# First modulation of a two-block transformer kernel: from 256-column tiles on two engines to eight 128-feature chunks on TensorE, woven into the products of the first four weight strips

## The edit

The shift and the scale of one chunk of 128 features are now made together, from one tile of two 128-column pieces of w_ada, all eight on TensorE. silu(c) is put in the first of 32 weight columns each (the other 31 are zero), and the eight matmuls of a chunk go in turn to four groups of 32 output rows. The chunk's sums are then turned to columns by a product with ones. In `begin`, the first four strips (before, three) are multiplied together chunk by chunk. Chunk k+1's modulation is multiplied ahead of chunk k's products, and turned after the first four of them. These strips are loaded and split in two halves. c is loaded as rows and turned on TensorE. x is turned tile by tile as its tiles land, its squares are summed by ScalarE on the untransposed tiles, and the small rows are loaded from ScalarE's queue instead of SyncE's. VectorE leaves out the five tiles. The core of the diff:

```diff
+        GROW = sb("GROW", [P, 2 * GEM], over=where["A_LO"] + 2048)
+        CWIDE = sb("CWIDE", [P, KC * 32], over=where["A_LO"] + 4096)
+        PBUF3 = sb("PBUF3", [P, KC * GEM], over=where["A_LO"] + 8192)
...
+        X_ORDER = (6, 7, 4, 5, 0, 1, 2, 3)
+        X_ACT = (0, 4, 6)
+
+        def first_tile(k):
+
+            if k < GEM_RING:
+                return GBUF[:, k * KC * GEM:(k + 1) * KC * GEM]
+            if k < GEM_RING + 3:
+                return PBUF[:, (k - GEM_RING) * KC * GEM:(k - GEM_RING + 1) * KC * GEM]
+            return PBUF3[:, :]
+
+        first_in = gem_in + pe_gem_in
+
+        def first_half(t, slot, half):
+
+            return t[:, slot * STRIP + half * STRIP // 2:slot * STRIP + (half + 1) * STRIP // 2]
+
+        def shift_and_scale(t, k):
+
+            return t[:, 0:2 * KC].rearrange("p (s k) -> p s k", s=2)[:, :, k:k + 1]
...
+            def load_chunk(k):
+
+                tile = first_tile(k).rearrange("p (k s n) -> p k s n", k=KC, s=2)
+                for i in range(2):
+                    sp.dma_start(tile[:, :, i, :], w_ada[:, :, i * D + k * P:i * D + (k + 1) * P]).then_inc(first_in[k], 16)
+
+            def load_halves(half):
+
+                for j in range(RING):
+                    src = w13[0][:, half * KC // 2:(half + 1) * KC // 2, j // 2 * P + j % 2 * FF:j // 2 * P + j % 2 * FF + P]
+                    sp.dma_start(first_half(RAW, j, half).rearrange("p (k n) -> p k n", k=KC // 2),
+                                 src).then_inc((first_raw, raw_in)[half][j], 16)
+
+            for i in range(TT):
+                sp.dma_start(XTOK[:, i * D:(i + 1) * D], a["x"][0, i * P:(i + 1) * P, :]).then_inc(x_in[i], 16)
+            load_chunk(0)
+            load_halves(0)
+            for k in range(1, 4):
+                load_chunk(k)
+            load_halves(1)
+            for k in range(4, KC):
+                load_chunk(k)
...
+            def begin(u0, hi, lo, each):
+
+                for k in range(KC):
+                    if k + 1 < KC:
+                        modulate(k + 1)
+                    if k == 0:
+                        pe.wait_ge(first_hi, RING)
+                    if k == KC // 2:
+                        pe.wait_ge(lo_ready, u0 + RING + RING)
+                    pe.wait_ge(each[0], each[1] + k + 1)
+                    at = [slice(s * STRIP + k * P, s * STRIP + (k + 1) * P) for s in range(RING)]
+                    for s, cut in enumerate(at):
+                        pe.matmul(bank[s][:, :], W_HI[:, cut], chunk(hi, k), start=k == 0, stop=False)
+                    if k + 1 < KC:
+                        turn_modulation(k + 1)
+                    if k == 0:
+                        pe.wait_ge(first_lo, RING)
+                    for s, cut in enumerate(at):
+                        pe.matmul(bank[s][:, :], W_LO[:, cut], chunk(hi, k), start=False, stop=False)
+                    pe.wait_ge(each[2], each[3] + k + 1)
+                    for s, cut in enumerate(at):
+                        mm = pe.matmul(bank[s][:, :], W_HI[:, cut], chunk(lo, k), start=False, stop=k == KC - 1)
+                        if k == KC - 1:
+                            mm.then_inc(strip_done, 1)
...
+            def modulate(k):
+
+                pe.wait_ge(first_in[k], 32)
+                tile = first_tile(k)
+                for i in range(KC):
+                    g = i % 4
+                    mm = pe.matmul(bank[6 + k % 2][32 * g:32 * g + 32, 0:GEM], CWIDE[:, 32 * i:32 * i + 32],
+                                   tile[:, i * GEM:(i + 1) * GEM], start=i < 4, stop=i >= 4)
+                mm.then_inc(gem_done, 1)
+
+            def turn_modulation(k):
+
+                pe.wait_ge(grow_ready, k + 1)
+                for i in range(2):
+                    at = k % 2 * GEM + i * P
+                    mm = pe.matmul(bank[5][:, i * KC + k:i * KC + k + 1], GROW[:, at:at + P], ONES[:, 0:1], start=True, stop=True)
+                mm.then_inc(mod_summed, 1)
...
+            pe.wait_ge(cond_in, 16 * 3)
+            pe.transpose(bank[3][:, 0:3 * KC], CROW[:, :], IDENT[0:3 * KC, 0:3 * KC]).then_inc(cond_turned, 1)
+            for t in range(TT):
+                pe.wait_ge(x_in[t], 16)
+                for k in X_ORDER:
+                    if t == 0 and k == 3:
+                        pe.wait_ge(cond_ready, 2)
+                    mm = pe.transpose(bank[k][:, t * P:(t + 1) * P], XTOK[:, t * D + k * P:t * D + (k + 1) * P], IDENT[:, :])
+                    if t == TT - 1:
+                        mm.then_inc(x_turned, 1)
+            pe.wait_ge(const_ready, 4)
+            pe.wait_ge(rows_in, 16 * 14)
+            pe.wait_ge(x_dve, 3)
+            for at, rows, n in ((16, ROWS1, V_ROWS), (128, ROWS2, M_CTX), (256, ROWS3, 2 * CK2)):
+                pe.transpose(bank[5][:, at:at + n], rows[:, :], IDENT[0:n, 0:n]).then_inc(cols_turned, 1)
+            pe.wait_ge(x_act, 1)
...
+            pe.wait_ge(cols_ready, 1)
+            turn_modulation(0)
+            pe.wait_ge(x_act, len(X_ACT))
+            pe.wait_ge(x_dve, KC - len(X_ACT))
+            keep_warm(4)
...
+                if u0 == U_FFN0:
+                    turn(0, u0, 0, split=1)
+                    with loop(act, chunks // 2 - 1) as it:
+                        turn(it, u0 + RING, 2)
+                else:
+                    with loop(act, chunks // 2) as it:
+                        turn(it, u0, 0)
...
+            def first_rows(k):
+
+                act.wait_ge(gem_done, k + 1)
+                if k >= 2:
+                    act.wait_ge(mod_summed, k - 1)
+                act.activation(GROW[:, k % 2 * GEM:(k % 2 + 1) * GEM], bank[6 + k % 2][:, 0:GEM], ACT.Copy).then_inc(grow_ready, 1)
...
+            for t in range(TT):
+                act.wait_ge(x_in[t], 16)
+                act.activation(SQ[:, :], XTOK[:, t * D:(t + 1) * D], ACT.Square, accum_out=STAT[:, 208 + t:209 + t]).then_inc(xsq_done, 1)
+                act.wait_ge(xsq_done, t + 1)
+            copy_x(X_ACT[0])
+            act.activation(RMS[:, 0:TT], STAT[:, 208:208 + TT], ACT.Sqrt, bias=CONST[:, 0:1], scale=1.0 / D).then_inc(std_ready, 1)
+            for n in X_ACT[1:]:
+                copy_x(n)
+            act.sem_inc(bank_free, RING)
+            first_rows(0)
+            first_halves(0)
+
+            def between_chunks(k):
+
+                if k + 1 < KC:
+                    first_rows(k + 1)
+                if k == 1:
+                    first_halves(1)
+
             for k in range(KC):
-                act.wait_ge(x_turned, k + 1)
-                act.activation(chunk(X, k), bank[k % RING][:, :], ACT.Copy).then_inc(x_ready, 1)
-                act.wait_ge(x_ready, k + 1)
-                if k >= 2:
-                    act.wait_ge(sq_used, k - 1)
-                square(k, k % 2)
-            token_rms()
-            for i, (dst, b) in enumerate(((COL1[:, 0:V_ROWS], 0), (COL2[:, :], 1), (COL3[:, :], 2))):
-                act.wait_ge(cols_turned, i + 1)
-                act.activation(dst, bank[b][:, 0:dst.shape[1]], ACT.Copy).then_inc(cols_ready, 1)
-            act.sem_inc(bank_free, RING)
-            for u in range(LEAD):
-                act.wait_ge(raw_in[u], 16)
-                act.activation(strip_of(W_HI, u), strip_of(RAW, u), ACT.Copy).then_inc(hi_ready, 1)
-            for i in range(3):
-                act.wait_ge(pe_gem_done, i + 1)
-                act.activation(GROW[:, i * GEM:(i + 1) * GEM], bank[(6, 7, 5)[i]][0:1, 0:GEM], ACT.Copy).then_inc(grow_ready, 1)
-            norm(0)
+                act.wait_ge(un_ready, un.add())
+                act.activation(chunk(H_HI, k), chunk(NRM, k % 4), ACT.Identity, bias=MOD[:, k:k + 1]).then_inc(nhi_ready, 1)
+                between_chunks(k)
...
+            for k in range(KC):
+                dve.wait_ge(mod_summed, k + 1)
+                after(dve.tensor_tensor(shift_and_scale(MOD, k), shift_and_scale(bank[5], k), shift_and_scale(COL2, k), ALU.add))
+                after(dve.scalar_tensor_tensor(out=AMOD[:, A_1 + k:A_1 + k + 1], in0=MOD[:, KC + k:KC + k + 1], scalar=1.0,
+                                               in1=COL1[:, V_NORM + k:V_NORM + k + 1], op0=ALU.add, op1=ALU.mult))
+                if k == 0:
+                    dve.wait_ge(rinv_ready, rinv.add())
+                if k >= 4:
+                    dve.wait_ge(h_ready, 2 + k - 3)
+                dve.scalar_tensor_tensor(out=chunk(NRM, k % 4), in0=chunk(X, k), scalar=AMOD[:, A_1 + k:A_1 + k + 1],
+                                         in1=bank[4][:, :], op0=ALU.mult, op1=ALU.mult).then_inc(un_ready, 1)
+                if k == 0:
+                    first_halves(0)
+                dve.wait_ge(nhi_ready, k + 1)
+                dve.scalar_tensor_tensor(out=chunk(H_LO, k), in0=chunk(NRM, k % 4), scalar=MOD[:, k:k + 1],
+                                         in1=chunk(H_HI, k).bitcast(F32), op0=ALU.add, op1=ALU.subtract).then_inc(h_ready, 1)
+                if k == 1:
```

(146 more changed lines are left out.)

30 lines of the change are left out of this document (7 added, 23 removed).

## The program it belongs to

```python
def modulate(x, w, shift, scale):
    return rms_norm(x, w) * (1 + scale[:, None, :]) + shift[:, None, :]
...
    c_act = jax.nn.silu(c)
    for l in range(DEPTH):
        mod = (jnp.einsum('bd,dn->bn', c_act, w_ada[l]) + b_ada[l]).reshape(b, N_SUB, 3, D_MODEL)
        h = modulate(x, norm_w[l, 0], mod[:, 0, 0], mod[:, 0, 1])
        x = x + 0.5 * mod[:, 0, 2][:, None, :] * swiglu(h, ffn_w13[l, 0], ffn_w2[l, 0])
```

## The kernel as it stood

| | before |
|---|---|
| median time | 1770.7 us (3 runs, 1770.69 to 1771.21) |
| the profiled execution's own time | 1770.72 us |
| its span | 1768.7 us |
| PE busy | 1723.8 us (97%) |
| DVE busy | 1106.3 us (63%) |
| ACT busy | 644.9 us (36%) |
| share of PE on the chain that ended last | 92% |

### One profiled run, no edit

How to read it: one execution, slowest core, us unless ns; L and a number is a source line. 1 busy time by engine, 2 the same in 40 slices (tenths; PEclk the granted TensorE clock), 3 DMA queues, 4 the chain that set the end, 5 groups by cost and what they waited for, 6 DMA issues and landing times.

```text
span 1768.7 us, 23519 instructions
## 1 busy us (share of the span) xinstructions
PE 1723.8 (97%) x8305; PEld 1403.4 (79%) x8305; DVE 1106.3 (63%) x1920; ACT 644.9 (36%) x935; POOL 76.0 (4%) x63
## 2 busy tenths in 40 slices
PE   5999999999999999999999999999999999999998
PEld 2788888888778867887888888888757888888887
DVE  6777677655655655559969973469586453434343
ACT  3442222233246563244222343442365342323231
POOL 2000000011000000200000000200000200000002
PEclk8999999999999999999999999999999999999999
DMA  8776566333323202536666532453400233333331
GB/s 277 221 230 198 183 190 216 114 101 94 98 75 101 84 1 60 157 117 204 193 208 197 160 99 82 141 170 96 84 1 25 72 107 95 96 95 102 88 95 48
DMA packets 361484, 219.97 MB, mean 124 GB/s; under 512 B 11576, under 2 KB 358724, under 8 KB 361412
## 3 DMA queue, kind: packets, MB, share of 16 engines
q1 hardware_dynamic: 361412, 219.03, 41.6%
HBM read 216.91 MB, written 2.11 MB: 124 GB/s over the span
## 4 chain that ended last, share of the span: by engine, by line
PE 92%; DVE 4%; ACT 1%; issue 1%; DMA 1%; SPq 1%; DVEq 0%; ACTq 0%
PE bank L642 26%; PE bank L643 26%; PE bank L644 26%; PE bank L672 2%; PE bank L673 2%; PE bank L676 2%; PE bank L773 1%; PE bank L762 1%; PE bank L832 1%; DVE GACC L1411 1%; PE bank L930 1%; PE bank L694 1%; PE bank L984 1%; PE bank L807 1%; DMA GBUF<-in_w_ada 1%
## 5 line engine op out<-in xcount | busy, mean ns | idle before, releaser
L642 PE MATMUL bank<-H_HI,W_HI 128*128 128x512 f32 x1304 | 508.4, 390 | 1.4 <-DVE W_LO L1387 1.2
L643 PE MATMUL bank<-H_LO,W_HI 128*128 128x512 f32 x1304 | 507.4, 389 | 0.0
L644 PE MATMUL bank<-H_HI,W_LO 128*128 128x512 f32 x1304 | 507.4, 389 | 0.0
L1082 ACT ACTIVATE W_HI<-RAW 128x1024 fp32r<-128x1024 f32 x279 | 293.4, 1055 | 478.5 <-PE bank L644 455.7
L1387 DVE TENSOR_TENSOR W_LO<-RAW,W_HI 128x1024 fp32r<-128x1024 f32 x282 | 345.6, 1226 | 86.4 <-ACT W_HI L1082 76.5
L642 PE MATMUL bank<-A_HI,W_HI 128*128 128x512 f32 x736 | 287.1, 390 | 0.0
L642 PEld LDWEIGHTS bank<-H_HI,W_HI 128*128 128x128 f32 x1304 | 244.1, 187 | 54.1 <-issue 2.9
L644 PE MATMUL bank<-A_HI,W_LO 128*128 128x512 f32 x736 | 286.4, 389 | 0.0
L643 PE MATMUL bank<-A_LO,W_HI 128*128 128x512 f32 x736 | 286.4, 389 | 0.0
L644 PEld LDWEIGHTS bank<-H_HI,W_LO 128*128 128x128 f32 x1304 | 244.1, 187 | 51.7
L643 PEld LDWEIGHTS bank<-H_LO,W_HI 128*128 128x128 f32 x1304 | 244.2, 187 | 51.4 <-issue 0.2
(11 more groups left out here) (263 smaller groups left out, 1558.0 us busy)
## 6 DMA issues: line engine op xcount, KB each, us to landing
RAW<-in_ffn_w SPq DMA_DIRECT2D x120, 512.0 KB, 4.8
GBUF<-in_w_ada SPq DMA_DIRECT2D x33, 1024.0 KB, 6.6
RAW<-in_mlp_w SPq DMA_DIRECT2D x64, 512.0 KB, 4.0
RAW<-in_w_in SPq DMA_DIRECT2D x57, 512.0 KB, 3.8
GBUF<-in_ada_w SPq DMA_DIRECT2D x24, 1024.0 KB, 6.8
RAW<-in_w_out SPq DMA_DIRECT2D x16, 512.0 KB, 3.9
RAW<-in_ffn_w SPq DMA_DIRECT2D x16, 384.0 KB, 3.5
RAW<-in_w_branch SPq DMA_DIRECT2D x8, 512.0 KB, 3.8
```

Of the source, the lines that this page charges most:

```text
L642: pe.matmul(dst, w_hi, x_hi, start=first and i == 0, stop=False)
L643: pe.matmul(dst, w_hi, x_lo, start=False, stop=False)
L644: mm = pe.matmul(dst, w_lo, x_hi, start=False, stop=last and i == len(blocks) - 1)
L1082: act.activation(strip_of(W_HI, slot), strip_of(RAW, slot), ACT.Copy).then_inc(hi_ready, 1)
```

## Expected

TensorE, busy 97% of the span, was taken as the bound. First product 21, products 21.8, modulation 15, low parts 5, fifth strip 6 gave 69 us against 72.6; taking 5 us gained, it predicted 1765.5 us, range 1756 to 1776.

## On the chip

Run time stayed within half a per cent, down by 0.25%.

| | before | after |
|---|---|---|
| median time | 1770.97 us (10 runs, 1770.11 to 1772.45) | 1766.21 us (10 runs, 1764.70 to 1770.02) |
| ratio to before, 95% interval | | 0.9975 (0.9966 to 0.9983) |
| profiled execution, its own time | 1770.72 us | 1765.26 us |
| its span | 1768.7 us | 1763.5 us |

The change takes 4.8 us off. In the two profiled executions it is 5.2 us of span. The first product starts 29.1 us earlier, so 24 us of what was gained at the start are given back within the first 70 us.

The account below looks back on a forecast made before the run.

Parts of the forecast that it names:

- The first product at about 21 us: Kernel start: the first product no longer waits for eight whole tiles and comes at about 21 us, 30 us earlier.
- Modulation and turns between the products: Within the first four strips: 1.6 us a chunk plus 0.5 for the turn, seven times, adding 15 us.
- The group effect: Modulation matmuls: four groups of output rows may overlap, cutting a chunk's 16 records from 3.6 us to 1.6 us.
- the sum: End of the first four strips: 21 + 21.8 + 15 + 5 + 6 = 69 us, against 72.6 before.
- The strongest way to a slower kernel: Interleaved modulation: groups don't overlap, seven chunks cost 2 us more each, time 1779 us; chance of slower overall 0.22.
- VectorE's low parts ... cost about 5 us: Within the first four strips: VectorE's low parts, four half strips twice, add about 5 us.
- Data at 380 GB/s: Loads at the start: some 380 GB/s, remaining chunks in by about 37 us, holding nothing up.
- The fifth strip's wait of 5 us: Before the fifth strip: all four slots come free together; split, table load, silu, product and low part cost about 5 us.
- The 1 us expected behind it: Behind the fifth strip's wait: 1 us more.
- idle counted twice: Early waits: some idle was held to be in the sum twice, so 5 us gained was taken.

## Afterwards

### Why the prediction was right, and where its terms were not

Forecast were 1765.5 us, with 1756 to 1776 as range; measured are 1766.21 us, and the ratio's interval lies below 1. The main cause of the gain is that TensorE now starts multiplying strips before the 8 MB of the first modulation are in, with modulation work between the products that costs 11 us. With all modulation put ahead of the first product the kernel took 1777.63 us, 11.4 us more, some 2.3 of them for a low clock at its first products. The 11 us are so few only because the eight matmuls of a chunk overlap in four groups of 32 output rows: with one group for all eight it took 1782.06 us, 15.9 us more, and more than before the change. The gain is small (4.8 us of the 29.1 by which the first product moved) because of three things that come back: 11.0 us of interleaved modulation, 4.6 us of waits and 1.6 us of low clock inside the four strips, and 4.55 us of waiting and 2.1 us of low clock before and behind the fifth strip.

The points of the prediction:

- The first product at about 21 us: the trace has 21.64.
- Modulation and turns between the products, put at seven times 2.1, 15 us: 11.0. The mechanism held, and the term was mis-sized. About 1.6 us are a count: modulation stands between the products six times, the turn seven times. The group effect was read from attention's products into two halves, where 128 columns took 0.077 us instead of 0.113, and with four groups I took 1.6 us a chunk. It is 1.0 (16 records between 44.21 and 45.21 us), and the turn 0.37 us instead of 0.5. Against this the products beside them are 0.33 us a chunk slower than their pace, which the sum didn't have; why stays open.
- The strongest way to a slower kernel, no overlap, was priced at 1779 us: with one group the kernel took 1782.06 us. The condition did not occur, and its price was 3 us too low.
- "VectorE's low parts ... cost about 5 us": here the step failed, although the waits come to 4.6 us. It isn't VectorE's work (four low parts are 2.5 us). ScalarE and VectorE stand in their programs for the second half strips, which land only from 29.0 to 31.6 us, with chunk 2's norm behind: one wait of 4.24 us, and 0.33 at the last chunk. Moving this split one chunk later brought 1761.66 us.
- Data at 380 GB/s, all chunks in by about 37 us, holding nothing up: this fails too. Pieces of 512 B came at 290 GB/s, and the second half strips, behind four chunks of such pieces, came late enough to be waited for. The last chunk's transfer was issued only at 38.7 us, but nothing waited for it. The rows read for the rate were of 1 KB pieces of w_ada and of x. With the modulation tiles loaded in 1 KB pieces (columns then wrongly paired, so only the loading compares), the wait fell from 4.24 to 1.96 us.
- The fifth strip's wait of 5 us: 4.55, and for the reason given. With three strips together and the fourth behind, it was gone and the kernel took 1761.73 us. The 1 us expected behind it didn't come; a low clock did.
- Left out of the sum altogether: the clock. Behind both long waits TensorE ran at 1.2 GHz for a while (granted 0.50 from 65.4 to 69.4 us), which cost 3.7 us in all.
- The sum gave about 69 us against 72.6, and the forecast of 5 us gained took another 1.4 us off for idle counted twice. The trace has no counterpart for that.

So the sum came out right because 4 us too many for the modulation and 1.5 too many around the fifth strip stood against 3.7 us of clock and the 1.4 us taken off; the first product, 0.6 later, and the early waits, 0.4 shorter, nearly cancel. The direction rests on the read overlap and on the early start, which the runs bear out; the closeness of 0.7 us doesn't.

### What to carry to other kernels

When a kernel's start is bound by a load that everything waits for, cut that load by what the first unit of work needs and put the preparing work one unit ahead of the bound engine's products; price it by what the bound engine pays in between, not by how far the start moves. Then look for what the new order makes come at once: here four slots freed together cost 4.55 us of waiting and 2.1 us of clock, more than the whole gain of 4.8, and with the fourth strip put behind the other three 4.5 us came back. And an engine's program should hold work in the order in which it is needed: the split of weights that are first needed with chunk 4 stood ahead of chunk 2's norm, and moving it one chunk later took 4.6 us off.

### What the runs showed of the hardware

- Four groups of 32 output rows overlap nearly fully: 16 records of 256 float32 columns took 3.57 us from the first one's start to the next product's in one group (30.48 to 34.05) and 1.00 us in four, a factor of 3.6. The Trainium skill ("TensorEngine Tiling (Array Packing)", section "Theoretical Speedup") gives up to 4 times for a dimension of 32 or less; the trace agrees.
- Pieces of 512 B loaded at 290 GB/s, pieces of 1 KB at 340 to 355 in the same stage of nearly the same kernel, and at 384 in the kernel before. The Trainium skill ("DMA: Bandwidth & Descriptors", section "Specifications") names 512 B as the least transfer for line rate. Here the measurement differs, and it decides: 512 B pieces stayed a sixth below 1 KB ones.
- TensorE ran at 1.2 GHz for a while behind waits of 4.24 and 4.55 us, and this cost 1.6 and 2.1 us. The cost did not follow the length of the wait: behind one of 1.96 us, in the kernel with 1 KB pieces, the granted clock was 0.67 over 5.1 us, and twelve products with the turn took the same 5.00 us as behind 4.24. Nor did every wait bring it: behind the 6.1 us at the start of the kernel after, in which TensorE had done nothing yet, the granted clock stayed at 1.00 (4 to 10 us), and so it did behind waits of 1.81 us in the kernel before (44.7 to 47 us) and of 0.87 us in the kernel with the later split (30 to 40 us).
